# The attention stage of a hybrid decoder step, ordered by head pair through a ring of six buffers instead of by head group

## The edit

- The order of `PAIRS` within a tile becomes s0, w0, s1, w1, s2, w2, s3, w3. `GROUPS` and the wait on a group's last pair go.
- `probs` becomes a ring of six buffers, each for one pair (2 heads of up to 1024 keys). Scores are issued up to five entries of `PAIRS` ahead of the pair being turned. DVE waits for the last turn of the slot's earlier pair before it writes.
- A turn step is now up to two blocks of one pair: four flips into one bank (two where a single block is left), and one copy to `pT`, by ACT for the first, third ... step of a pair and by DVE for the others. `pT` is a ring of four.
- A values step is the same two blocks: for each block and KV group one multiplication of 128 columns (one head), where it was 512 columns (four heads). There are 264 blocks of pairs, in 112 double and 40 single steps.
- The compressed branch is turned after the tile's second "s" pair. The first values of a tile (s0) clear the bank, and wait for y of the tile before.
- SP loads the sample group's first pages once the pair w1 of the last tile is turned.

The diff, cut to its core:

```diff
-GROUPS = [(kind, i) for i in range(PT) for kind in "sw"]
-PAIRS = [x for i in range(PT) for x in [("c", i, 0)] + [(kind, i, c) for kind in "sw" for c in range(HPG)]]
+PAIRS = [x for i in range(PT) for x in [("c", i, 0)] + [(kind, i, c) for c in range(HPG) for kind in "sw"]]
...
+P_RING = 6
+PT_RING = 4
+TURN_BANKS = 3
...
+def probs_slot(e):
+    return (e - e // 9 - 1 + 2) % P_RING
...
+    def values(keep):
+        while len(late) > keep:
+            x = late.pop(0)
+            steps.append(x)
+            if x[0] == "values":
+                e, b = x[1]
+                if PAIRS[e][0] == "w" and PAIRS[e][2] == HPG - 1 and b + 2 >= blocks(e):
+                    steps.append(("y", PAIRS[e][1]))
+    def ahead(e):
+        return LAST_UNIT[min(e + P_RING - 1, len(PAIRS) - 1)] + 1
+    score(ahead(0))
+    for e, (kind, i, c) in enumerate(PAIRS):
+        if kind == "c":
+            continue
+        firsts = list(range(0, blocks(e), 2))
+        for at, b in enumerate(firsts):
+            steps.append(("turn", (e, b)))
+            left = max(0, ahead(e) - issued)
+            score(issued + -(-left // (len(firsts) - at)))
+            values(1)
+            late.append(("values", (e, b)))
+        if kind == "s" and c == 1:
             steps.append(("c_turn", i))
...
+            values(1)
+            late.append(("c_values", i))
+    values(0)
...
+def on_act(x):
+    return x[0] == "turn" and x[1][1] // 2 % 2 == 0
...
-        probs = {"s": view(region_w, 8448, HEADS, SEQ), "w": view(region_w, 16640, HEADS, WCOLS)}
+        probs = [view(region_w, 8448 + KVH * SEQ * j, KVH, SEQ) for j in range(P_RING)]
...
-        pT = [view(region_w, 22784 + 1024 * j, KVH, 512) for j in range(2)]
+        pT = [view(region_w, 22784 + 512 * j, 2, KVH, P) for j in range(PT_RING)]
...
-                    pe.wait_ge(norm_done, last_pair(j) + 1)
-                    for c in range(HPG):
-                        m = flip(ps[:, 4 + k % 3, c * P:(c + 1) * P],
-                                 probs[kind][:, g * HPG + c, b * P:(b + 1) * P])
+                    pe.wait_ge(norm_done, e + 1)
+                    for j in range(min(2, blocks(e) - b)):
+                        for g in range(KVH):
+                            m = flip(ps[:, 4 + k % TURN_BANKS, (2 * j + g) * P:(2 * j + g + 1) * P],
+                                     probs[probs_slot(e)][:, g, (b + j) * P:(b + j + 1) * P])
                     m.then_inc(turned, 1)
...
-                    for g in range(KVH):
-                        gp = slice(g * HD, (g + 1) * HD)
-                        m = mm(ps[gp, 7, :], (v_s if kind == "s" else v_w)[:, first // P + b, gp],
-                               pT[f % 2][:, g, :], False, kind == "w" and b == blocks(j) - 1)
+                    turn_out(pe, k)
+                    if kind == "s" and c == 0 and b == 0 and i >= 1:
+                        pe.wait_ge(y_nsa, i)
+                    for j in range(min(2, blocks(e) - b)):
+                        for g in range(KVH):
+                            gp = slice(g * HD, (g + 1) * HD)
+                            m = mm(ps[gp, 7, c * P:(c + 1) * P],
+                                   (v_s if kind == "s" else v_w)[:, first // P + b + j, gp],
+                                   pT[k % PT_RING][:, j, g, :], kind == "s" and c == 0 and b + j == 0,
+                                   kind == "w" and c == HPG - 1 and b + j == blocks(e) - 1)
                     m.then_inc(values_done, 1)
...
+                    was = [x for x in last_turn if x < e and probs_slot(x) == probs_slot(e)]
+                    if a == 0 and was:
+                        dve.wait_ge(turned, last_turn[max(was)] + 1)
```

More of the change, by code:

```diff
@@ L117, with blocks @@
 LAST_UNIT = [max(n for n, u in enumerate(UNITS) if u[0] == e) for e in range(len(PAIRS))]
[L120 to L129, removed]
+P_RING = 6
+PT_RING = 4
+TURN_BANKS = 3
+def blocks(e):
+    return key_cols(*PAIRS[e][:2])[0] // P
+def probs_slot(e):
+    return (e - e // 9 - 1 + 2) % P_RING
 def attention_steps():
@@ L135, in attention_steps @@
     issued = 0
+    late = []
     def score(upto):
@@ L144, in score @@
         issued = max(issued, upto)
[L146 to L161, removed]
-            steps.append(("c_turn", i))
[L163 to L178, removed]
-    return steps
+    def values(keep):
[20 more added lines that the diff above has]
+        if kind == "s" and c == 1:
+            steps.append(("c_turn", i))
+            values(1)
+            late.append(("c_values", i))
+    values(0)
+    return steps
+def on_act(x):
+    return x[0] == "turn" and x[1][1] // 2 % 2 == 0
 def act_order(steps):
@@ L188, in act_order @@
             continue
[L189 to L193, removed]
+        if x[0] not in ("turn", "c_turn"):
+            continue
+        need = LAST_UNIT[x[1][0] if x[0] == "turn" else 9 * x[1]]
         while pending and pending[0][1] <= need:
             order.append(pending.pop(0))
[L196 to L199, removed]
+        if on_act(x):
+            order.append(x)
+        order += pending
+        pending = []
     return order + pending
-def bank_uses(steps):
-    return {x: k for k, x in enumerate(x for x in steps if x[0] in ("c_turn", "turn"))}
 FM_A = ([("z", j, "act") for j in range(4)]
@@ L541, in build, with turn_out @@
         steps = attention_steps()
[L542 to L557, removed]
+        turns = [x for x in steps if x[0] in ("turn", "c_turn")]
+        nth_turn = {x: k for k, x in enumerate(turns)}
+        last_turn = {x[1][0]: k for k, x in enumerate(turns) if x[0] == "turn"}
+        act_count = [sum(on_act(y) for y in turns[:k + 1]) for k in range(len(turns))]
+        def turn_out(eng, k):
+            if on_act(turns[k]):
+                eng.wait_ge(act_turned, act_count[k])
+            else:
+                eng.wait_ge(dve_turned, k + 1 - act_count[k])
         def spread(ap, n, axis=2):
@@ L716, in _ @@
                     sp.wait_ge(consts_in, NCONST)
-                    sp.wait_ge(turned, bank_use["turn", (len(GROUPS) - 2, PT - 1, 1)] + 1)
+                    sp.wait_ge(turned, last_turn[len(PAIRS) - 1 - HPG] + 1)
                 else:
@@ L945, in _ @@
                 pool.wait_ge(pool_chain, rms_chain[0])
-                for h in (c, c + HPG):
-                    x = probs[kind][:, h, 0:cols]
+                for g in range(KVH):
+                    h = g * HPG + c
+                    x = probs[probs_slot(e)][:, g, 0:cols]
                     m = pool.tensor_scalar(x, x, inv[:, b, h:h + 1], gates[:, i, b * HEADS + h:b * HEADS + h + 1],
@@ L1053, in _ @@
                         m.then_inc(probs_ready, 1)
-                elif what == "turn" and n[2] == 0:
-                    f, k = nth_block[n[:2]], bank_use[what, n]
+                else:
+                    k, w = nth_turn[what, n], min(2, blocks(n[0]) - n[1])
                     act.wait_ge(turned, k + 1)
-                    if f >= 2:
-                        act.wait_ge(values_done, f - 1)
-                    nc.scalar.copy(pT[f % 2][:, 0, :], ps[:, 4 + k % 3, :]).then_inc(act_turned, 1)
+                    if k >= PT_RING:
+                        act.wait_ge(values_done, k - PT_RING + 1)
+                    nc.scalar.copy(pT[k % PT_RING][:, 0:w, :, :].rearrange("p b g t -> p (b g t)"),
+                                   ps[:, 4 + k % TURN_BANKS, 0:w * KVH * P]).then_inc(act_turned, 1)
             for f in range(2):
@@ L1321, in _ @@
             for what, n in steps:
-                k = bank_use.get((what, n))
-                if k is not None:
-                    bank_is_free(pe, k)
+                k = nth_turn.get((what, n))
+                if k is not None and k >= TURN_BANKS:
+                    turn_out(pe, k - TURN_BANKS)
                 if what == "scores":
@@ L1343, in _ @@
                     pe.wait_ge(norm_done, 9 * n + 1)
-                    flip(ps[:, 4 + k % 3, 0:P], lc[:, :, :].rearrange("p h n -> p (h n)")).then_inc(turned, 1)
+                    flip(ps[:, 4 + k % TURN_BANKS, 0:P], lc[:, :, :].rearrange("p h n -> p (h n)")).then_inc(turned, 1)
                 elif what == "c_values":
-                    pe.wait_ge(dve_turned, nth_dve["c_turn", n] + 1)
-                    if n >= 1:
-                        pe.wait_ge(y_nsa, n)
+                    turn_out(pe, nth_turn["c_turn", n])
@@ L1349, in _ @@
                     for c in range(HPG):
[L1350 removed]
+                        m = mm(ps[:, 7, c * P:(c + 1) * P], vc_bd[:, c, :, :].rearrange("p g d -> p (g d)"), probT_c,
+                               False, False)
+                    m.then_inc(values_done, 1)
                 elif what == "turn":
[L1352 to L1354 removed]
@@ L1358, in _ @@
                     m.then_inc(turned, 1)
                 elif what == "values":
[L1360 to L1364, removed]
-                    for g in range(KVH):
-                        gp = slice(g * HD, (g + 1) * HD)
```

(37 more changed lines are left out.)

5 lines of the change are left out of this document (3 added, 2 removed).

## What the kernel has to compute

```python
s_c = q . kc * scale + bias; p_c = softmax over compressed blocks of 64 keys; o_c = p_c @ vc
s_s = q . ks * scale + bias; p_s = softmax over the selected keys;          o_s = p_s @ vs
s_w = q . kw * scale + bias; p_w = softmax over the local window (512 back); o_w = p_w @ vw
o   = g_c * o_c + g_s * o_s + g_w * o_w;   y = o * silu(z)
```

## The kernel as it stood

| | us |
|---|---|
| median of three runs | 1247.98 |
| the profiled execution | 1246.11 |
| its span, first to last instruction | 1244.3 |
| PE, DVE, ACT, POOL busy in the span | 1101.1, 508.3, 369.7, 291.7 |
| attention of the prompt, from 395 to 735 in the span | 340.0 |
| PE busy in that stretch | 263.58 |

### One profiled run, no edit

One profiled execution on the slowest core, in us unless ns is written; L12 is line 12 of the kernel. 1 busy time (PEld: TensorE's weight loads), 2 busy tenths in 40 slices (PEclk: granted clock), 3 DMA queues, 4 the chain that ended last, 5 costly groups with the idle time before them and its releaser, 6 DMA issues.

```text
span 1244.3 us, 14223 instructions
## 1 busy us (share of the span) xinstructions
PE 1101.1 (88%) x5553; PEld 822.5 (66%) x5553; DVE 508.3 (41%) x1048; ACT 369.7 (30%) x632; POOL 291.7 (23%) x395
## 2 busy tenths in 40 slices
PE   5999999999997675877888876899999999998997
PEld 3555547999997343434444444688688888997884
DVE  1222213111232343454555523544469996315222
ACT  1011103111111333344354410322237777114111
POOL 1223317320001656355354400000101221000110
PEclk9999999999998677788898886799999999998999
DMA  9110034232103100000000056222231110601221
GB/s 311 35 43 26 16 75 115 75 92 51 41 11 96 41 1 1 1 1 1 1 1 1 1 177 162 83 87 89 68 90 35 34 35 18 203 1 56 68 102 59
DMA packets 70448, 74.69 MB, mean 60 GB/s; under 512 B 21730, under 2 KB 55570, under 8 KB 70383
## 3 DMA queue, kind: packets, MB, share of 16 engines
q1 hardware_dynamic: 65260, 69.15, 17.8%
q0 software_dynamic: 2496, 3.04, 0.8%
q10 hardware_dynamic: 2626, 1.62, 0.5%
HBM read 62.16 MB, written 16.34 MB: 63 GB/s over the span
## 4 chain that ended last, share of the span: by engine, by line
PE 81%; POOL 6%; ACT 4%; DVE 2%; issue 2%; DMA 2%; SPq 1%; ACTq 0%; POOLq 0%; DVEq 0%
PE ps L1192 74%; PE ps L1196 7%; POOL region_w L948 4%; POOL inv L942 2%; ACT region_w L1051 1%; DMA region_y<-in_w_in_a 1%; ACT L1135 1%; ACT region_w L1135 1%; ACT region_w L1059 1%; DMA region_w<-in_cache_win 1%; POOL inv L930 1%; DVE region_w L1758 0%; DMA region_w<-rel_rows_dram 0%; SPq L722 0%; SPq L724 0%
## 5 line engine op out<-in xcount | busy, mean ns | idle before, releaser
L1196 PE MATMUL ps<-ident,region_w 128*128 128x128 f32 (+2 forms) x738 | 116.6, 305 | 87.4 <-POOL region_w L948 66.6
L1196 PEld LDWEIGHTS ps<-ident,region_w 128*128 128x128 f32 (+2 forms) x738 | 92.1, 156 | 153.2 <-issue 114.4
L1192 PE MATMUL ps<-h1T_hi,w_c_hl 128*128 128x352 f32 x768 | 151.1, 326 | 12.9 <-ACT region_w L1135 8.7
L1192 PE MATMUL ps<-hT_hi,w_fm_hl 128*128 128x352 f32 x768 | 146.5, 324 | 2.8 <-DVE w_fm_hl L1629 2.8
L1192 PEld LDWEIGHTS ps<-h1T_hi,w_c_hl 128*128 128x128 f32 x768 | 129.0, 190 | 17.7 <-ACT region_w L1135 13.1
L1192 PEld LDWEIGHTS ps<-hT_hi,w_fm_hl 128*128 128x128 f32 x768 | 127.7, 188 | 3.0 <-DVE w_fm_hl L1629 2.9
L829 POOL TENSOR_SCALAR ms<-ss 128x1 f32<-128x1 f32 (+1 forms) x27 | 12.6, 468 | 386.4 <-ACT region_w L1185 177.3
L1192 PE MATMUL ps<-region_y,region_w 128*128 128x512 f32 (+3 forms) x288 | 100.4, 507 | 0.0
L948 POOL TENSOR_SCALAR region_w<-region_w,inv,gates 128x640 f32<-128x640 f32 (+7 forms) x128 | 98.7, 781 | 6.7
L1192 PE MATMUL ps<-region_w 128*128 128x512 f32 (+4 forms) x308 | 98.9, 514 | 1.4 <-DVE region_w L1816 1.4
L1059 ACT COPY region_w<-ps 128x512 f32<-128x512 f32 x66 | 38.6, 585 | 199.0 <-PE ps L1196 199.0
(11 more groups left out here) (243 smaller groups left out, 1488.5 us busy)
## 6 DMA issues: line engine op xcount, KB each, us to landing
region_w<-in_x_prompt SPq DMA_DIRECT2D x16, 512.0 KB, 3.5
region_w<-in_w_in_c SPq DMA_DIRECT2D x16, 512.0 KB, 3.9
rel_rows_dram<-rel_once_dram SPq DMA_DIRECT2D x8, 576.0 KB, 5.5
region_w<-in_w_in_a SPq DMA_DIRECT2D x16, 256.0 KB, 3.6
region_w<-in_w_in_a SPq DMA_DIRECT2D x8, 512.0 KB, 3.7
region_w<-in_cache_nsa SPq DMA_DIRECT2D x16, 256.0 KB, 3.0
x_dram<-region_w SPq DMA_DIRECT2D x8, 512.0 KB, 2.6
region_w<-in_w_out_c SPq DMA_DIRECT2D x2, 2048.0 KB, 9.9
```

The source lines that it names most:

```text
L1192: return nc.tensor.matmul(out, l, r, start=start, stop=stop, skip_group_check=True)
L1196: return nc.tensor.transpose(out, x, ident[0:k, 0:k])
```

## Timing with the edit

Faster: a run takes 5.5% less time than it did.

The changed kernel takes 1182.4 us, the median of four runs (1178.4 to 1184.6), against 1250.9 of the kernel before in the same comparison: a ratio of 0.945, 95% interval 0.9405 to 0.9496. Forecast were 1195 us and a range of 1169 to 1232. The direction, the stage and the two terms of the gain were right; the gain is almost a third larger than forecast (some 66 us instead of 51).

The account below looks back on a forecast made before the run. PE was taken to be held up in the attention by waits for POOL's last product of a group and the low clock after them. Values +30, idle -58, clock -26, copies +3 sum to -51: 1246.1 to 1195 us, range 1169 to 1232.

Parts of the forecast that it names:

- the two terms of the gain: In the attention stage: less PE idle time, -58 us, and less time lost to the low clock, -26 us.
- Idle time: PE in the attention: the wait for a group's last pair goes, 18 of 76 us stay, -58 us.
- the 18 us that were to stay: PE idle time left in the attention: start, POOL's pace in tiles 0 and 1, and the waits for y.
- at most the 0.8 that the row shows once, 6 in all: PE's wait for y once a tile: at most 0.8 us each, 6 us in all.
- Clock: PE in the attention: of 40 us lost to the low clock after waits, 14 stay, -26 us.
- Values: Value products cut in four, 264 to 1056 instructions: 97 us against 67, +30 us, bounds +23 and +64.
- Flips: PE's flips in the attention keep number and price, 0.124 to 0.128 us each: 0.
- Scores: PE's score units in the attention keep number and price, 0.96 us for 512 keys: 0.
- Copies: Copies on ACT and DVE are hidden, except when one comes late: +3 us.
- Rival A: Values: array halves do not overlap at 128 columns; values 131 us instead of 97, kernel 1229 us; chance 0.15.
- Rival B: Copy of a pair's first blocks waits behind exponentials on ACT, replacing the wait on POOL: 1300 us; chance 0.06.
- Rival C: PE in the attention stays at the low clock because pieces are short: near 1396 us; chance 0.04.

Follow-up runs that it names:

- Run 2: The changed kernel with scores issued two pairs ahead instead of five: 1240.5 us, 0.9945 of the kernel before.
- run 6: The kernel before, with 13 idle products that nobody reads on PE ahead of each group's wait for POOL: 1225.7 us, 0.9808 of the kernel before.
- run 7: The kernel before, with 26 idle flips of the identity on PE ahead of each group's wait for POOL: 1226.9 us, 0.9824 of the kernel before.
- run 8: The changed kernel with exponentials ahead of the first turn's copy on ACT and the compressed row summed one unit earlier on DVE: 1175.3 us, 0.94 of before.
- Run 4: The changed kernel with one block instead of two in each turn and values step: 1225.4 us, 0.9786 of the kernel before.

## Looking back

### Why the prediction was right, and where its sizes were off

- **The bound was read rightly**: PE's idle time behind POOL and the low clock after it. Run 2 brings the idle time and the low clock back, and most of the gain goes; runs 6 and 7 keep the wait for a whole group, raise the clock and gain part of it.
- **Idle time, forecast -58**: from 76.4 to 13.4, **-63**. Of the 18 us that were to stay, 6 were for y. The list of waits has 1.4 for it in the stage: values run two turns behind their turn, so something stands between. The step "at most the 0.8 that the row shows once, 6 in all" was mis-sized. The waits for POOL in the first two tiles were there, 8.8 us, but most of them were not its pace: with run 8's two orders on ACT and DVE ahead of it, 2.9 are left.
- **Clock, forecast -26**: by the prices after (flips 80, values 81, scores 76, compressed branch 17, sum 254), PE's busy 259.9 holds some 6 us of low clock, against 40: **-34**. That the 40 were the clock was only worked out ahead; run 6 measures 35 of them.
- **Values, forecast +30**: 112 x 0.59 + 40 x 0.37 = 81 against 67, **+14**, under the lower bound of +23. **Flips, forecast 0**: 112 x 0.585 + 40 x 0.37 = 80 against 68, **+12**. **Scores, forecast 0**: a unit of 512 keys that stands alone between other shapes takes 1.06, as nearly all 44 do now; the 0.96 was half of two in a row. 44 x 1.06 + 12 x 0.85 + 12 x 0.63 + 28 x 0.42 = 76 against 71, **+5**. These three steps failed together: a rim belongs to every stretch of one shape, 0.15 us for flips and values and 0.2 for scores (1.06 for one unit, 1.92 for two). I had put none on flips ("0.124 to 0.128 in either row", both rows of eight in a stretch), too little on lone score units and more than there is on the values' pieces. Their sum, +31 against +30, hides it. Run 4 separates rim and content. The trace before had both rows, four flips alone at 0.59 and one unit alone at 1.06:

```profile
642.85 0.66 PE L1196 MATMUL ps<-ident,region_w 128*128 128x128 f32 x4
643.44 1.35 PE L1192 MATMUL ps<-region_q 64*128 64x128 f32 x8
...
702.65 1.13 PE L1192 MATMUL ps<-region_q 64*128 64x512 f32 x4
703.71 1.08 PE L1192 MATMUL ps<-region_w,region_q 128*64 128x512 f32 x4
```

- **Copies, forecast +3**: no wait for a copy is in the list; **0**. ACT's 96 copies came out as costed: 68 of 512 columns at 578 ns and 28 of 256 at 372.
- Sum of the measured terms: -63 - 34 + 31 = -66, the stage's own difference of 66.5 (339.8 to 273.3) within rounding. Forecast was -51. Idle time, clock, values and copies erred to one side by 5, 8, 16 and 3 us, flips and scores to the other by 12 and 5; so the total is nearer than its terms, which is luck.
- **Rival A** (no overlap, double step near 1.0) fell by the 0.59. **Rival B** (copies behind exponentials) did not show in the copies; a form of it did in the first tile, where exponentials stood behind a copy, 7 us of the stage with the compressed sum. **Rival C** (low clock stays) fell by the 1.00 after 437. The Trainium skill's rule on transposes (TensorE: Matmul & The Clock Gate, PE-mode transpose), by which flips would not hold the clock, does not agree with run 7, where flips alone in the pauses gave 0.95 against 0.82.
- What stays open: whether a deeper lookahead would have helped with the wait for a whole group kept (run 2 shows only that the wait on one pair is not enough), whether the order of the kinds is worth 4 us or nothing, which of the two edits of run 8 gave how much, and which two instructions of a values step run together.

### What to carry to other kernels

A wait for a group's last member can cost twice, as here: once for itself, and once for the low clock that follows; price both before cutting work finer. Finer steps pay if the lookahead covers the whole chain behind a step, in-order queues included, and the same cut with too short a lookahead gave nearly nothing (run 2). Each change of shape on PE had a rim here, so after cutting fine, put steps of one shape next to each other.

### What the runs showed of the hardware that was not expected

- A stretch of flips or of 64-column products between others pays about 0.15 us once, whatever its length: 0.37, 0.585 and 1.02 us for two, four and eight flips; 0.37, 0.59 and 1.02 for one, two and four blocks' values. For scores it is about 0.2: 1.06 and 1.92 for one and two units of 512 keys. The Trainium skill's rule that a change of tiling mode drains TensorE (TensorEngine Tiling (Array Packing), Tiling Modes) agrees in kind; that a drain is what costs the rim is not shown by any run here.
- Idle products or flips on PE during a wait, that nothing reads, made a kernel whose 14 waits for POOL are 3.6 to 7.1 us long about 2% faster.
